# First layer's tail: attention output scaled before the convolution's last taps and sum, channel-group means between the output units

**Profile.** How to read it: one execution, slowest core, us unless ns; L and a number is a source line. 1 busy time by engine, 2 the same in 40 slices (tenths; PEclk the granted TensorE clock), 3 DMA queues, 4 the chain that set the end, 5 groups by cost and what they waited for, 6 DMA issues and landing times.

```text
span 1456.6 us, 18601 instructions
## 1 busy us (share of the span) xinstructions
PE 1443.0 (99%) x7257; PEld 1211.6 (83%) x7257; DVE 1221.3 (84%) x1081; ACT 992.3 (68%) x874; POOL 149.8 (10%) x216
## 2 busy tenths in 40 slices
PE   9999999999999999999999999999999999999998
PEld 8978888888898788888888888888888888888886
DVE  7977666677686798998988988988898898898997
ACT  6567434365546678777777777777777777777774
POOL 8305300000262011000000000000000000000200
PEclk9999999999999999999999999999999999999999
DMA  9504955546501399999999999999999999999994
GB/s 350 178 18 156 316 189 197 180 150 207 191 30 52 121 360 408 408 401 393 363 388 392 368 377 402 363 379 398 371 364 396 387 371 386 394 366 374 408 402 165
DMA packets 206450, 441.34 MB, mean 303 GB/s; under 512 B 7153, under 2 KB 52394, under 8 KB 206298
## 3 DMA queue, kind: packets, MB, share of 16 engines
q1 hardware_dynamic: 202848, 424.78, 79.3%
q0 software_dynamic: 3472, 15.38, 2.7%
q10 hardware_dynamic: 42, 0.01, 0.0%
HBM read 433.32 MB, written 10.49 MB: 305 GB/s over the span
## 4 chain that ended last, share of the span: by engine, by line
PE 95%; DVE 2%; ACT 1%; issue 1%; DMA 0%; DVEq 0%; ACTq 0%
PE bank L1577 25%; PE bank L1579 25%; PE bank L1578 25%; PE bank L1645 8%; PE bank L1648 4%; PE bank L1894 2%; PE bank L2054 2%; PE bank L1776 1%; PE bank L1633 1%; PE bank L1876 1%; PE bank L1875 1%; DVE w_l L310 0%; PE bank L1765 0%; PE bank L1978 0%; ACT xn L1178 0%
## 5 line engine op out<-in xcount | busy, mean ns | idle before, releaser
L310 DVE TENSOR_TENSOR w_l<-raw,w_h 128x2048 fp32r<-128x2048 f32 x402 | 920.0, 2291 | 141.5 <-ACT w_h L305 140.7
L305 ACT ACTIVATE w_h<-raw 128x2048 fp32r<-128x2048 f32 x402 | 771.5, 1919 | 360.7 <-PE bank L1579 266.1
L1577 PE MATMUL bank<-w_h,hs_h 128*128 128x512 f32 x892 | 354.2, 397 | 1.0 <-DVE hs_l L1046 0.6
L1579 PE MATMUL bank<-w_h,hs_l 128*128 128x512 f32 x892 | 348.5, 391 | 0.0
L1578 PE MATMUL bank<-w_l,hs_h 128*128 128x512 f32 x892 | 347.8, 390 | 0.0
L1579 PEld LDWEIGHTS bank<-w_h,hs_l 128*128 128x128 f32 x892 | 167.5, 188 | 35.9
L1577 PEld LDWEIGHTS bank<-w_h,hs_h 128*128 128x128 f32 x892 | 167.7, 188 | 35.3 <-issue 1.8
L1578 PEld LDWEIGHTS bank<-w_l,hs_h 128*128 128x128 f32 x892 | 167.9, 188 | 33.0
L1577 PE MATMUL bank<-w_h,ma_h 128*128 128x512 f32 x448 | 174.8, 390 | 0.0
L1579 PE MATMUL bank<-w_h,ma_l 128*128 128x512 f32 x448 | 174.5, 390 | 0.0
L1578 PE MATMUL bank<-w_l,ma_h 128*128 128x512 f32 x448 | 174.5, 390 | 0.0
(11 more groups left out here) (320 smaller groups left out, 1570.0 us busy)
## 6 DMA issues: line engine op xcount, KB each, us to landing
raw<-in_moe_w_in SPq DMA_DIRECT2D x224, 1024.0 KB, 7.1
raw<-in_moe_w_out SPq DMA_DIRECT2D x112, 1024.0 KB, 6.7
raw<-in_ffn_w_in SPq DMA_DIRECT2D x22, 1024.0 KB, 5.0
raw<-in_hgrn_w_in SPq DMA_DIRECT2D x16, 1024.0 KB, 5.3
raw<-in_ffn_w_out SPq DMA_DIRECT2D x11, 1024.0 KB, 4.9
raw<-in_ab_w_in SPq DMA_DIRECT2D x9, 1024.0 KB, 11.0
raw<-in_ab_w_out SPq DMA_DIRECT2D x4, 1024.0 KB, 4.9
raw<-in_hgrn_w_out SPq DMA_DIRECT2D x4, 1024.0 KB, 4.8
```

Source lines behind the costliest of these rows:

```text
L305: act.activation(w_h[:, u0 % S, :], raw[:, u0 % R, :], ACT.Copy).then_inc(w_high, 1)
L310: eng.tensor_tensor(w_l[:, u0 % S, :], raw[:, u0 % R, :], w_h[:, u0 % S, :], ALU.subtract).then_inc(w_low, 1)
L1577: pe.matmul(o, a_high, b_high, start=start, stop=False, skip_group_check=True)
L1579: return pe.matmul(o, a_low, b_high, start=False, stop=stop, skip_group_check=True)
```

**Old kernel.**

| | before |
|---|---|
| time, median of 3 | 1458.93 us (1457.87 to 1458.99) |
| profiled execution, its own time | 1458.37 us |
| its span | 1456.6 us |
| TensorE matmul busy | 1443.0 us, 99% |
| VectorE / ScalarE busy | 84% / 68% |
| chain of waits, TensorE's share | 95% |
| DMA queue q1, share of 16 engines | 79.3% |

**Task.**

```python
o = rms_norm(jnp.concatenate(outs, axis=2), subln_gain) * (1.0 - lam_init)     # attention
...
y = lax.conv_general_dilated(g, dw[:, None, :], ...) + dw_bias                 # 31 taps, causal
yf = y.astype(jnp.float32).reshape(b, s, CONV_GROUPS, CONV_WIDTH // CONV_GROUPS)
mean = jnp.mean(yf, axis=-1, keepdims=True)
var = jnp.mean(jnp.square(yf - mean), axis=-1, keepdims=True)
yn = ((yf - mean) * lax.rsqrt(var + EPS)).reshape(b, s, CONV_WIDTH) * gn_gain + gn_bias
return jax.nn.silu(yn)
...
x = x + jnp.concatenate([a, c], axis=-1) @ ab_w_out[j]
```

**Patch.** On TensorE, taps 8 to 14 of the last chunk (instead of 11 to 14) stand behind the attention's transposes, value products and mean squares, and none stands between the transposes and the value products. The two matmuls for the group means move from ahead of `ab_out_unit(0)` to between `ab_out_unit(0)` and `(1)`, and the variances from the middle of unit 0 to the middle of unit 1. On VectorE, the scaling of the attention output and its low part stand ahead of the last two taps and the sum, and the split of the second output weight unit stands ahead of the subtraction of the means.

```diff
@@ -729,11 +729,7 @@
             row_max(5)
             conv_taps(1, 6, 8)
             weights(1, p_1)
-            conv_taps(1, 8, TAPS - PE_TAPS)
-            dve.wait_ge(c_pe, 1)
-            dve.wait_ge(c_y, 4 * TAPS - 2 * PE_TAPS)
-            dve.tensor_tensor(conv_y[:, 2:4, :], bank[:, 0, :].rearrange("p (a t) -> p a t", a=2), conv_y[:, 2:4, :],
-                              ALU.add).then_inc(c_sum, 1)
+            conv_taps(1, 8, 14)
             dve.wait_ge(sub_g, 1)
             for b in range(2):
                 dve.wait_ge(a_rs, b + 1)
@@ -743,11 +739,16 @@
                 dve.wait_ge(a_h, b + 1)
                 dve.tensor_tensor(h_l[:, 2 * b:2 * b + 2, :], q_raw[:, b, :].rearrange("p (a t) -> p a t", a=2),
                                   h_h[:, 2 * b:2 * b + 2, :], ALU.subtract).then_inc(a_l, 1)
+            conv_taps(1, 14, TAPS - PE_TAPS)
+            dve.wait_ge(c_pe, 1)
+            dve.wait_ge(c_y, 4 * TAPS - 2 * PE_TAPS)
+            dve.tensor_tensor(conv_y[:, 2:4, :], bank[:, 0, :].rearrange("p (a t) -> p a t", a=2), conv_y[:, 2:4, :],
+                              ALU.add).then_inc(c_sum, 1)
+            split_low(dve, U_AB_OUT + 1)
             for b in range(2):
                 dve.wait_ge(g_m, b + 1)
                 v = conv_y[:, 2 * b:2 * b + 2, :]
                 dve.tensor_tensor(v, v, bank[:, 2 + b, :].rearrange("p (a t) -> p a t", a=2), ALU.subtract).then_inc(g_c, 1)
-            split_low(dve, U_AB_OUT + 1)
             for b in range(2):
                 dve.wait_ge(g_rs, b + 1)
                 v = conv_y[:, 2 * b:2 * b + 2, :]
@@ -1778,13 +1779,12 @@
                 return last
 
             conv_part(0, 0, PE_TAPS)
-            conv_part(1, 0, 9)
+            conv_part(1, 0, 8)
             for h in range(HEADS):
                 pe.wait_ge(s_w, 4 + h + 1)
                 pe.transpose(bank[:, 2 + h, 0:P], p_0[:, 0, h, :], ident[:])
                 pe.transpose(bank[:, 2 + h, P:2 * P], p_1[:, 0, h, 0:P], ident[:])
                 pe.transpose(bank[:, 2 + h, 2 * P:3 * P], p_1[:, 0, h, P:2 * P], ident[:]).then_inc(a_t, 1)
-            conv_part(1, 9, 11)
             pe.wait_ge(v_cp, 2)
             for b in range(2):
                 for h in (2 * b, 2 * b + 1):
@@ -1805,18 +1805,20 @@
             for b in range(2):
                 pe.wait_ge(a_sq, b + 1)
                 pe.matmul(bank[:, 4 + b, :], mean_all[:], sq[:, b, :], start=True, stop=True).then_inc(a_ms, 1)
-            conv_part(1, 11, PE_TAPS).then_inc(c_pe, 1)
-            pe.wait_ge(c_sum, 1)
-            for b in range(2):
-                pe.matmul(bank[:, 2 + b, :], mean_64[:], conv_y[:, 2 * b:2 * b + 2, :], start=True, stop=True).then_inc(g_m, 1)
+            conv_part(1, 8, PE_TAPS).then_inc(c_pe, 1)
+            def means():
+                pe.wait_ge(c_sum, 1)
+                for b in range(2):
+                    pe.matmul(bank[:, 2 + b, :], mean_64[:], conv_y[:, 2 * b:2 * b + 2, :], start=True, stop=True).then_inc(g_m, 1)
 
             def variances():
                 for b in range(2):
                     pe.wait_ge(g_sq, b + 1)
                     pe.matmul(bank[:, 2 + b, :], mean_64[:], sq[:, b, :], start=True, stop=True).then_inc(g_v, 1)
 
-            ab_out_unit(0, variances)
-            ab_out_unit(1)
+            ab_out_unit(0)
+            means()
+            ab_out_unit(1, variances)
             ab_out_unit(2)
             ab_out_unit(3)
             norm_turn(1)
```

**Estimate beforehand.** The prediction took TensorE, busy for 99% of the span, to bound the kernel. Unit 2's start 2.6 us later, kept by every later stage, gave 1458.9 + 2.6 = 1461.5 us, range 1459.3 to 1464.2 us.

**Effect.** Run time stayed within half a per cent, up by 0.25%.

| | before | after |
|---|---|---|
| median | 1458.61 us (9 runs, 1457.87 to 1460.89) | 1462.56 us (9 runs, 1460.91 to 1464.84) |
| ratio, 95% interval | | 1.0025 [1.0017, 1.0033] |
| profiled execution, its own time | 1458.37 us | 1460.91 us |
| its span | 1456.6 us | 1459.1 us |
| TensorE matmul busy | 1443.0 us | 1442.7 us |

The kernel became slower by a quarter of a per cent, 3.6 us by the ratio (the two medians are 3.95 us apart). The profiled execution of after is the fastest of its nine, so its trace shows the smaller part of the loss, 2.5 us of span.

The account below looks back on a forecast made before the run.

Parts of the forecast that it names:

- Unit 0 starts at 100.0 instead of 102.0 us: Start of the output projection on TensorE: attention scaling no longer follows the convolution's sum, so unit 0 starts near 100.0 us.
- The variances start at 110.0 us: Group norm on TensorE: variances start 10.0 us behind unit 0's start, after one and a half units and the means.
- The chain behind them takes 7.4 us: Group norm, from the variances' start to the end of the first low part: 7.4 us, all of it latency.
- TensorE idles 2.9 us in front of unit 2: Output projection: TensorE reaches unit 2 at 114.6 us but gets its operand at 117.5 us, 2.9 us idle.
- Unit 2 starts 2.6 us later: Output projection: unit 2 starts 2.6 us later than before, when it started near 114.9 us.
- Every later stage keeps the shift: Stages after unit 2: residual norm moves along with unit 2's end; all later stages are TensorE-bound and keep 2.6 us.
- The clock as a risk of 0.2: Idle time before unit 2 may cost TensorE its full clock, adding about 2 us, to 1463.5 us; chance 0.2.
- The way out: Expert stage: paced by weight transfers, not TensorE, it absorbs the later start as loads run ahead, leaving 1459.0 us.

**Why the prediction held, and where its terms were off.**

The forecast was 1461.5 us, 1459.3 to 1464.2, slower by 2.6 us; 1462.56 us was measured, slower by 3.6 us by the ratio 1.0025 [1.0017, 1.0033]. The forecast put 0.58 on a change within 0.2% and 0.38 on a slowdown of more than that; the measured ratio lies in the second, the less expected of the two, though its interval reaches into the first.

The main cause: the change lets TensorE start the output projection 1.9 us earlier but runs the group norm's variances 5.35 us later, as they went back by one unit of matmuls and the means, and the group norm's own latency, 7.4 us from the variances to the operand of unit 2, then sticks out by 2.84 us. Before, the variances stood in the middle of unit 0, with one and a half units (8.2 us) of matmuls and their own 1.7 us beside that latency; now half a unit (2.7 us) and the 1.7 us are left. Three runs bear this out. With the means moved into unit 0 and the variances right behind it, the second weight unit's split behind the subtraction of the means, and everything else as changed, the kernel took 1459.80 us, ratio 1.0008 [0.9998, 1.0017], against 1462.62 us for the change beside it. With the chain made shorter by leaving out silu and its table load, the wait fell from 2.84 to 1.58 us and the time to 1461.51 us. With the means and variances moved alone, without the early attention output, the wait in front of unit 2 was again 2.85 us and the time 1468.45 us; its profile shows 5.7 us lost to half clock behind this wait and one in front of unit 0.

The steps in turn:

- Unit 0 starts at 100.0 instead of 102.0 us, as the attention output no longer stands behind the sum: 100.13 against 102.01 us. Held. Little of it is gain, as the forecast's own times imply (TensorE through with unit 1 at 114.6 instead of 114.9 us): the last matmul of unit 1 starts at 114.47 against 114.56 us, because the means now stand behind unit 0.
- The variances start at 110.0 us: 110.21 us. The chain behind them takes 7.4 us: 7.43 us. Held.
- TensorE idles 2.9 us in front of unit 2: 2.84 us. Held. The terms were rounded up on both sides: 110.0 + 7.4 is 117.4 us and not 117.5, and 110.0 + 1.7 + 2.7 is 114.4 us and not 114.6.
- Unit 2 starts 2.6 us later, 117.5 against 114.9 us: 117.70 against 114.79 us, 2.9 us later, and the stage after unit 3 starts 3.04 us later (128.71 against 125.67 us). The term was too small by some 0.4 us: the old start was read 0.1 us too late, the new one reckoned 0.2 us too early, and the first matmul behind the wait takes 0.1 us more of TensorE's time than one in the stream (0.33 us to the next start instead of 0.23).
- Every later stage keeps the shift: in the pair of profiles it shrinks at one place. The transposes in front of the router are 2.97 us late (488.74 against 485.77 us), the first transposes inside the expert stage 2.52 us (515.97 against 513.45 us), and the span 2.5 us. Between the two marks lies the router stage, 27.68 us before and 27.23 us after. The clock fell there in both profiles (0.75 over 490 to 496 us before, 0.80 over 496 to 502 us after). The same stretch took 27.03 us in the two profiles in which the clock stayed at 1.00 there (the second profile of the changed kernel, and the one with the chain made shorter) and 27.86 to 28.64 us in the other four, all with a fall. So the 0.45 us given back is most likely chance between two executions, and the change costs some 3.0 us where nothing else differs.
- The clock as a risk of 0.2 with 2 us behind it: the chance looks too low, the size was near. In one of two profiled executions of the changed kernel the granted clock fell to half (1.2 GHz) right behind the wait (0.57 over 118 to 122 us), and units 2 and 3 took 12.64 instead of 11.01 us, 1.6 us more. The Trainium skill, "TensorE: Matmul & The Clock Gate", Part 1, says that the array has these two levels, and that idle time drops it to the lower one; this trace agrees, and the other one, with a wait of the same length, stayed at 1.00. Executions of the changed kernel at a mean clock of 1.0 took 1460.98, 1460.65 and 1461.61 us, and the five of the kernel before 1457.55 to 1459.65 us; the means of the two groups are 2.8 us apart, about the wait alone. Executions of the changed kernel at 0.996 or 0.997 took 1462.57 to 1464.84 us, but those falls can lie in other stages too. That the clock makes the rest of the median is not shown: with the wait filled by matmuls that nobody reads the median was 1462.61 us beside 1462.62 us.
- The way out, that the expert stage is paced by its loads and absorbs the later start: it did not. The shift is 2.5 us at 513 us and 2.3 us at 1449 us of the span.

What the prediction did not price is that each half of the change alone is no better than both together. With the early attention output alone, the sum came at 103.1 instead of 99.9 us, TensorE waited 3.56 us for it, the means behind the wait ran at half clock, unit 2 started 4.4 us later than before, and the kernel took 1463.56 us, ratio 1.0026 [1.0015, 1.0037]. With the means and variances moved alone, TensorE idled 2.83 us in front of unit 0, as the means had filled most of the time in which its operand is made, and unit 0 started no earlier; ratio 1.0060 [1.0045, 1.0076]. VectorE can have only one of the two ready first, attention output or sum; TensorE has one work item to bridge the other, and the group norm needs the rest of the bridge.

Open: what makes up the some 0.6 us between the 3.0 us by which the stage after unit 3 starts late and the 3.6 us of the ratio. The clock behind the wait (1.6 us where it fell) and the clock in the router stage (0.2 to 1.6 us) are both large enough.

**What to carry to other kernels.**

When a dependent chain of another engine hangs on a matmul, count the work that stands behind that matmul, not the work ahead of it: starting the stream 1.9 us earlier was worth nothing, as 1.7 us of it were the means, which only moved behind the first unit, and the variances went back by one unit, so that the chain of 7.4 us lost its cover. Small statistics matmuls belong as early as their operand exists, in the middle of a unit if need be; here moving them half a unit forward, with one weight split set behind them on VectorE, took the ratio from 1.0026 to 1.0008. Before a filler is moved, look at what it had bridged: the means had hidden most of 2.8 us in front of unit 0.

**What the runs showed of the hardware.**

Waits of about 2.8 us can cost TensorE its full clock, and need not. Of four such waits in front of an output unit, in three profiles (two of the changed kernel, one with the means and variances moved alone), three were followed by a stretch at half clock: granted clock 0.57 over 118 to 122 us, 0.51 over 105 to 112 us and 0.50 over 126 to 132 us. A matmul in them starts 0.43 us after the one before instead of 0.23 us. The fourth stayed at 1.00:

```profile
112.00:118.00 6.00, 3.16 (x14) 2.29 (x13) 4.19 (x4) 5.78 (x10) 0.00 (x0) 1.00 0.08 5
118.00:122.00 4.00, 4.00 (x19) 3.28 (x18) 2.29 (x2) 4.00 (x3) 0.00 (x0) 1.00 0.66 258
```

These are the stretches around the wait in the first profile of the changed kernel. The wait of 1.58 us with the shorter chain was followed by full clock in its profile, and half clock followed a wait of 3.56 us with the early attention output alone and, with the means and variances moved alone, a wait of 2.54 us for weights at 19.5 us (0.50 over 20 to 22 us). The kernel before has such a fall too, in the router stage (0.75 over 490 to 496 us), around a wait of only 0.79 us. The stretch from the transposes in front of the router to the first ones inside the expert stage took 27.0 us in the two of eight profiles without a fall and 27.2 to 28.6 us in the six with one, so a single execution of either kernel varies by up to 1.6 us for this reason alone.

ScalarE's table load took 1.28 us on the chain. The Trainium skill, "ScalarE: Activation LUTs", "What ACT_TABLE_LOAD costs", gives about 1283 ns for the load and adds some 1.4 us of drain. This trace agrees with the first and shows no such drain: the exponential ends at 113.85 us, the load runs from 113.87 us, and silu starts at 115.17 us.
